# A hybrid decoder layer on eight cores: own tokens reordered, seven sigmoid buffers, memory loads first, fewer gathered rows, and masks added to the logits by TensorE

### What does this kernel compute?

```python
h = rms_norm(x)
pool, q, k, v, qi, ki, wi, xq, gates = split(h @ w_in)       # w_in: 2048 x 10052
A = pool_out(causal averages over 2, 4, 8, 16 tokens of pool)
q, k, qi, ki = rotary(...)                                   # q, k normalised per head
score = sum_h relu(qi_h . ki) * wi_h                         # the indexer, causal
idx = top_k(score, 256)
B = softmax(q . k[idx] / sqrt(128)) @ v[idx] @ w_attn_out
C = cross attention of xq (4 heads) into rms_norm(mem)       # 256 memory rows
x = x + (sig(gA) * A + sig(gB) * B + sig(gC) * C) @ w_o
h2 = rms_norm(x)
g = argmax(h2 @ w_group); e1, e2 = top2(experts of group g)
x = x + sum over e1, e2 of w_e * (silu(h2 @ Wg_e) * (h2 @ Wu_e)) @ Wd_e
```

### What was edited?

1. Own tokens: the angles of all eight tiles are computed at once at the start, the first two sine tables follow at the start and the other six in the last steps; evictions come before the norms of later tiles.
2. Keys: seven sigmoid buffers in place of three, and ScalarE takes part of the counting from query tile 4 on instead of from tile 6.
3. Attention: the stored mask is -1e30 or 0 instead of 0 or 1; TensorE adds it to the logits in PSUM by a matmul with the identity, and VectorE's multiply and its buffers are gone.
4. Cross attention: the memory rows are loaded first, the normalised tokens after the memory weights, and the pooling weights early into the same buffer; casts are moved between stages and at most two are under way at once.
5. Experts: the weights of the first two are loaded during the router, list entries without a token are skipped by the gather, and the six gather buffers are zeroed first.

```diff
-    CASTS_ATTN = min(3 * NE, CASTS_TAIL + 10)
-    CASTS_CROSS = min(3 * NE, CASTS_ATTN + 4)
-    CASTS_POOL = min(3 * NE, CASTS_CROSS + 4)
+    CASTS_ATTN = min(3 * NE, CASTS_TAIL + 8)
+    CASTS_CROSS = min(3 * NE, CASTS_ATTN + 6)
+    CASTS_POOL = min(3 * NE, CASTS_CROSS + 2)
     NGATE = 3 * KC * len(NTC)
-    SHARED = max(1, NS - 2)
+    SHARED = max(1, NS - 4)
...
     def cast(e, q):
         x, m = q // 3, q % 3
-        if q >= 4:
-            e.wait_ge(sem["cast%d" % (q % 4)], 16 * (q // 4))
+        if q >= 2:
+            e.wait_ge(sem["cast%d" % ((q - 2) % 4)], 16 * ((q - 2) // 4 + 1))
...
+        NT0 = min(2, NTB)
+        table_of = lambda n: n - 6 + NT0 if n >= 6 and n - 6 + NT0 < NTB else -1
...
+            angles()
+            table(0)
             norm(0)
             norm(1)
+            if NT0 > 1:
+                table(1)
             evict_xT(0)
             for n in range(NI + 3):
+                if n + 1 < NI:
+                    evict_xT(n + 1)
                 if n + 2 < NI:
                     norm(n + 2)
-                if n + 1 < NI:
-                    evict_xT(n + 1)
-                if n < NTB:
-                    table(n)
                 if real(n - 3):
                     qi_out(n - 3)
                 if real(n - 1):
                     head_scale(n - 1)
-                if real(n):
-                    angles(n)
+                if table_of(n) >= 0:
+                    table(table_of(n))
...
-        sgt = [warea[:, 16384 + 1024 * i:17408 + 1024 * i].bitcast(F32) for i in range(3)]
+        sgt = [warea[:, 16384 + 1024 * i:17408 + 1024 * i].bitcast(F32) for i in range(3)] + [tab[i][:].rearrange("p t c -> p (t c)")[:, 512 * h:512 * (h + 1)] for i in range(2) for h in range(2)]
+        NSG = len(sgt)
...
-                if u >= 3:
-                    e.wait_ge(sem["g_st%d" % (u % 3)], 16 * (u // 3))
-                e.activation(out=sgt[u % 3][:, 0:w], in_=psKV[u % 3][:, 0:w], func=AF.Sigmoid, bias=bgT[:, br * 16 + j:br * 16 + j + 1], scale=1.0).then_inc(sem["g_sig"], 1)
+                if u >= NSG:
+                    e.wait_ge(sem["g_st%d" % (u % NSG)], 16 * (u // NSG))
+                e.activation(out=sgt[u % NSG][:, 0:w], in_=psKV[u % 3][:, 0:w], func=AF.Sigmoid, bias=bgT[:, br * 16 + j:br * 16 + j + 1], scale=1.0).then_inc(sem["g_sig"], 1)
...
-                v.tensor_scalar(mb[q % 3][:], sm[:, p * 1024:(p + 1) * 1024], lo[:, 0:1], None, op0=ALU.is_ge).then_inc(sem["k_mask"], 1)
+                v.tensor_scalar(mb[q % 3][:], sm[:, p * 1024:(p + 1) * 1024], lo[:, 0:1], NEG, op0=ALU.is_lt, op1=ALU.mult).then_inc(sem["k_mask"], 1)
...
+                if h == 0 and c == 0:
+                    e.wait_ge(sem["c_mTe"], fills_before(w + 1))
+                e.matmul(psL[u % 3][:, 0:n], lhsT=KTb[w % 2][:, c, h, :], rhs=qT[:, h, q0:q0 + n], start=True, stop=False)
+                e.matmul(psL[u % 3][:, 0:n], lhsT=identb[:], rhs=mkb[w % 2][:, c, j0:GS, :].rearrange("p j t -> p (j t)"), start=False, stop=True).then_inc(sem["c_log"], 1)
...
+                e.wait_ge(sem["c_exp"], u + 1)
                 j0 = j0_of(G, b)
                 for j in range(j0, GS):
-                    ins = e.matmul(out_ps(x % 2, j), lhsT=pm[u % 3][:, j, :], rhs=Vb[w % 2][:, c, h, :], start=(c == 0 and j in (j0, 3)), stop=(c == 7), skip_group_check=True)
+                    ins = e.matmul(out_ps(x % 2, j), lhsT=pT[u % 3][:, j, :], rhs=Vb[w % 2][:, c, h, :], start=(c == 0 and j in (j0, 3)), stop=(c == 7), skip_group_check=True)
...
-                    e.wait_ge(sem["c_mul"], u - 2)
+                    e.wait_ge(sem["c_pv"], u - 2)
...
+                if w >= 2:
+                    v.wait_ge(sem["c_log"], 48 * (w - 1))
+                v.tensor_copy(mkb[w % 2][:, :, j, :], psX[:, :].rearrange("p (c t) -> p c t", c=8)).then_inc(sem["c_mTe"], 1)
...
-                v.tensor_tensor(out=pm[u % 3][:, j0:GS, :], in0=pT[u % 3][:, j0:GS, :], in1=mkb[w % 2][:, j0:GS, c, :], op=ALU.mult).then_inc(sem["c_mul"], 1)
-                if c == 2 and 6 * w + h >= 1:
+                if c == 2 and (h or (w and blocks[w - 1][0] == G)):
...
+                e.dma_start(out=mt[i][:], in_=mem[i * 128:(i + 1) * 128, :]).then_inc(sem["x_m%d" % i], 16)
             e.dma_start(out=gmem[:], in_=gmem_d[:, :]).then_inc(sem["x_c"], 16)
             e.dma_start(out=gxq[:], in_=gxq_d[:, :]).then_inc(sem["x_c"], 16)
             e.dma_start(out=gxk[:], in_=gxk_d[:, :]).then_inc(sem["x_c"], 16)
-            for i in range(2):
-                e.dma_start(out=mt[i][:], in_=mem[i * 128:(i + 1) * 128, :]).then_inc(sem["x_m"], 16)
-            e.dma_start(out=hT[:], in_=hT_scr[:, :, :]).then_inc(sem["x_c"], 16)
+            e.wait_ge(sem["x_wkv"], 32)
+            e.dma_start(out=hT[:], in_=hT_scr[:, :, :]).then_inc(sem["x_hT"], 16)
             e.dma_start(out=attnT, in_=aT_scr[:, :, :]).then_inc(sem["x_aT"], 16)
...
+            e.wait_ge(sem["x_mm"], 2)
+            for q in range(2):
+                e.dma_start(out=wbuf[:, 6144 * q:6144 * (q + 1)], in_=w_up[:, 6144 * q:6144 * (q + 1)]).then_inc(sem["wup"], 16)
             for q in range(CASTS_ATTN, CASTS_CROSS):
+                e.wait_ge(sem["x_oev"], 1 + 4 * (NS - 1) * (q - CASTS_ATTN) // (CASTS_CROSS - CASTS_ATTN))
                 cast(e, q)
...
+            e.wait_ge(sem["o_mm"], 4 * NS)
+            for i in range(4):
+                e.wait_ge(sem["cast%d" % i], 32)
+            for x in range(2):
+                for m in range(3):
+                    e.dma_start(out=We[x][:, m, :], in_=wtab[m][x * 128:(x + 1) * 128, :]).then_inc(sem["we%s%d" % ("ggd"[m], x)], 16)
             e.wait_ge(sem["o_sc"], 32 * NS)
...
+            rows_end = e.to_reg(NOWN - 1)
+
             def gather(t):
                 kind, x = slots[tiles[t][0]]
                 if kind == "o" and x == 0:
@@ -1985,8 +2000,10 @@
                 if t >= 6:
                     e.wait_ge(sem["e_T"], 2 * (t - 5))
                 e.indirect_dma_start(out=hg[t % 6][:], out_offset=None, in_=h2_scr[:, :],
-                                     in_offset=bass.IndirectOffsetOnAxis(ap=entry(t)[:, 0:1], axis=0)).then_inc(sem["e_h%d" % (t % 6)], 16)
-
+                                     in_offset=bass.IndirectOffsetOnAxis(ap=entry(t)[:, 0:1], axis=0),
+                                     bounds_check=rows_end, oob_is_err=False).then_inc(sem["e_h%d" % (t % 6)], 16)
+
+            e.wait_ge(sem["e_z"], 6)
...
+            for i in range(6):
+                v.memset(hg[i][:], 0.0).then_inc(sem["e_z"], 1)
...
+    wbig = sb(stD, "wbig", [128, 2 * 24576], BF16)
+    mergedT = wbig[:, 0:KC * NOWN].rearrange("p (k t) -> p k t", k=KC)
+    Wo = wbig[:, KC * NOWN:KC * NOWN + 4 * KC * 512].rearrange("p (g k c) -> p g k c", g=4, k=KC)
+    We = [wbig[:, 24576 * i:24576 * (i + 1)].rearrange("p (m c) -> p m c", m=3) for i in range(2)]
```

More of the change, by code:

```diff
@@ L181, in stage_own @@
         rs = [sb(st, "rs%d" % i, [128, 1]) for i in range(2)]
-        ang = [sb(st, "ang%d" % i, [128, 384]) for i in range(2)]
-        angi = [sb(st, "angi%d" % i, [128, 192], I32) for i in range(2)]
-        cs = [sb(st, "cs%d" % i, [128, 192]) for i in range(2)]
+        cs = sb(st, "cs", [128, NS, 192])
         tang = sb(st, "tang", [128, 8, 128])
@@ L223, in load, with store_table @@
                 e.dma_start(out=xt[g % 2][:], in_=x_own[g * 128:(g + 1) * 128, :]).then_inc(sem["a_x%d" % (g % 2)], 16)
+            def store_table(q):
+                e.wait_ge(sem["a_ts"], q + 1)
+                e.dma_start(out=tab_scr[q, :, :], in_=tang[:].rearrange("p t c -> p (t c)")).then_inc(sem["a_tst"], 16)
             for g in range(min(3, NI)):
                 load(g)
-            for n in range(NI):
+            for q in range(NT0):
+                store_table(q)
+            for n in range(NI + 3):
                 if n + 3 < NI:
                     load(n + 3)
-                e.wait_ge(sem["a_xT0"], n + 1)
-                e.wait_ge(sem["a_xT1"], n + 1)
-                e.dma_start(out=hT_scr[:, :, n * 128:(n + 1) * 128], in_=xT[n % 2][:]).then_inc(sem["a_h%d" % (n % 2)], 16)
-                if n < NTB:
-                    e.wait_ge(sem["a_ts"], n + 1)
-                    e.dma_start(out=tab_scr[n, :, :], in_=tang[:].rearrange("p t c -> p (t c)")).then_inc(sem["a_tst"], 16)
+                if n < NI:
+                    e.wait_ge(sem["a_xT0"], n + 1)
+                    e.wait_ge(sem["a_xT1"], n + 1)
+                    e.dma_start(out=hT_scr[:, :, n * 128:(n + 1) * 128], in_=xT[n % 2][:]).then_inc(sem["a_h%d" % (n % 2)], 16)
+                if table_of(n) >= 0:
+                    store_table(table_of(n))
             for i in range(2):
@@ L348, in weights @@
                     e.dma_start(out=wst[kc % 2][:], in_=w_kv[:, (kc + 2) * 1600:(kc + 3) * 1600]).then_inc(sem["a_w%d" % (kc % 2)], 16)
+            e.wait_ge(sem["a_ang"], 1)
```

(86 more changed lines are left out.)

68 lines of the change are left out of this document (26 added, 42 removed).

### Where does the old version spend its time?

One profiled execution on the slowest core, in us unless ns is written; L12 is line 12 of the kernel. 1 busy time (PEld: TensorE's weight loads), 2 busy tenths in 40 slices (PEclk: granted clock), 3 DMA queues, 4 the chain that ended last, 5 costly groups with the idle time before them and its releaser, 6 DMA issues. The chain is left out here.

```text
span 4226.9 us, 56116 instructions; the slowest of 8 cores (4106.2 to 4226.9 us)
## 1 busy us (share of the span) xinstructions
PE 2743.2 (65%) x17960; PEld 1523.7 (36%) x17960; DVE 1818.8 (43%) x2993; ACT 1357.2 (32%) x2938; POOL 959.8 (23%) x990
## 2 busy tenths in 40 slices
PE   2334888878887577874165672244778936765887
PEld 1222444434343232321033341122334525544565
DVE  2562236748696924536654562111463221111222
ACT  2442343443434213534575682121100101111222
POOL 0334566556564300000000000000110030111132
PEclk8666999989998789987587895676788858888899
DMA  6323555555454674770365456706696239999964
GB/s 152 107 80 74 114 109 112 107 110 114 102 109 96 135 172 101 157 159 25 112 155 129 116 152 123 135 0 100 132 241 185 90 104 277 250 265 263 258 132 89
DMA packets 143389, 574.99 MB, mean 136 GB/s; under 512 B 47120, under 2 KB 68752, under 8 KB 117264
## 3 DMA queue, kind: packets, MB, share of 16 engines
q0 software_dynamic: 43312, 259.90, 35.4%
q1 hardware_dynamic: 62304, 240.31, 18.0%
q10 hardware_dynamic: 37488, 71.19, 4.7%
HBM read 707.02 MB, written 231.24 MB: 222 GB/s over the span
## 5 line engine op out<-in xcount | busy, mean ns | idle before, releaser
L644 PE MATMUL p_psKV<-s_warea,s_xarea 128*128 128x512 bf16 x3072 | 722.9, 394 | 0.0
L902 DVE TENSOR_SCALAR_CACHE_REDUCE s_cjunk<-s_sm,s_mid 128x4096 uint8<-128x4096 f32 (+6 forms) x120 | 481.2, 4010 | 13.5 <-DVE s_mid L905 0.5
L644 PEld LDWEIGHTS p_psKV<-s_warea,s_xarea 128*128 128x128 bf16 x3072 | 303.7, 101 | 367.4 <-issue 57.9
L1181 ACT ACTIVATE s_pT<-p_psL,s_ssk 128x512 bf16<-128x512 f32 (+3 forms) x576 | 312.2, 579 | 136.6 <-PE p_psL L1109 121.2
L1236 DVE TENSOR_TENSOR s_pm<-s_pT,s_mkb 128x512 bf16<-128x512 bf16 (+3 forms) x576 | 203.2, 357 | 160.3 <-ACT s_pT L1181 116.3
L1122 PE MATMUL p_psO<-s_Vb,s_pm 128*128 128x132 bf16 x1728 | 202.0, 227 | 96.5 <-DVE s_pm L1236 85.8
L685 PE MATMUL p_psKV<-s_warea 128*128 128x512 bf16 x768 | 185.2, 403 | 85.4 <-ACT s_warea L802 45.0
L2024 PE MATMUL p_psHT<-s_identb,s_hg 128*128 128x128 bf16 x704 | 58.6, 244 | 228.4 <-DMA s_hg<-h_scr,s_idx 211.3
L875 DVE SCALAR_TENSOR_TENSOR s_sm<-s_rh,s_sgn,s_sm 128x512 f32<-128x512 f32 x216 | 195.4, 905 | 23.7 <-ACT s_rh L783 1.3
L1122 PEld LDWEIGHTS p_psO<-s_Vb,s_pm 128*128 128x128 bf16 x1728 | 117.8, 99 | 223.7 <-issue 214.3
L1109 PE MATMUL p_psL<-s_qT,s_KTb 128*128 128x512 bf16 (+3 forms) x576 | 198.0, 346 | 0.1
(11 more groups left out here) (329 smaller groups left out, 4808.2 us busy)
## 6 DMA issues: line engine op xcount, KB each, us to landing
wtab<-w_exp POOLq DMA_DIRECT2D x48, 2048.0 KB, 18.3
s_We<-wtab SPq DMA_DIRECT2D x48, 2048.0 KB, 26.2
s_xarea<-xT_all POOLq DMA_DIRECT2D x64, 512.0 KB, 8.1
sg_scr<-s_warea ACTq DMA_DIRECT2D x96, 256.0 KB, 2.2
s_sg<-sg_scr SPq DMA_DIRECT2D x32, 768.0 KB, 9.9
s_Vb<-V_scr SPq DMA_DIRECT2D x12, 1584.0 KB, 13.8
s_KTb<-KT_scr SPq DMA_DIRECT2D x12, 1536.0 KB, 9.4
s_wst<-w_kv ACTq DMA_DIRECT2D x16, 800.0 KB, 4.5
```

The costliest lines, as they stand in the source:

```text
L644: ins = e.matmul(psKV[c][:, :], lhsT=xT[t % 4][:, kc, :], rhs=WA[:, kc, c * 512:(c + 1) * 512], start=(kc == 0), stop=(kc == KC - 1))
L902: step(v.tensor_scalar(cjunk[:, 0:A], sm[:, 0:A], mid[:, 0:1], None, op0=ALU.is_ge, op1=ALU.add, accum_out=cnt[:, it:it + 1]))
L1181: e.activation(out=pT[u % 3][:, j0:GS, :].rearrange("p j t -> p (j t)"), in_=psL[u % 3][:, 0:128 * (GS - j0)], func=AF.Exp, scale=ssk[:, 8 ...
```

### How long did it take before?

| | |
|---|---|
| median of 3 runs | 4230.44 us (4222.92 to 4236.64) |
| the profiled execution | 4228.52 us |
| its span, slowest core | 4226.9 us (cores 4106.2 to 4226.9) |
| PE busy | 2743.2 us (65%) |
| DVE busy | 1818.8 us (43%) |
| ACT busy | 1357.2 us (32%) |
| POOL busy | 959.8 us (23%) |
| 3072 matmuls of 512 columns in the key projection (L644) | 722.9 us of PE, 0.235 us each |
| mean DMA rate | 136 GB/s |

### What was expected?

No single engine was taken to bound the kernel; each stage had its own limit. Stage gains summed to 350 us, less 20 us for transfers that meet: 4230 - 330 = 3900 us, range 3800 to 4040 us.

### Did it help?

Run time went down by 3.6%.

The kernel after takes 4087.62 us as a median of 4 runs (4066.38 to 4285.8), against 4233.54 us of before (median of 4). Some runs of the programs here show one die or both at a lower granted clock and are some per cent longer, and comparisons leave them out. The ratio is 0.9641, with a 95% interval from 0.9595 to 0.9687, so the change gains about 152 us (4233.54 x 0.0359) and the kernel ends near 4082 us.

A forecast was written before the change was run, and what follows sets the result against it.

The forecast's parts named there:

- 20 us go to transfers that now meet.: Whole kernel: a deduction of 20 us from the 350 us summed by stage, for transfers that now meet.
- four casts moved elsewhere: Cross attention: loading memory first and moving four casts elsewhere were together to give 80 us.
- The experts, 45 us for 12 MB loaded early and 25 us for skipped rows,: Expert stage, bound by transfers: two experts' weights moved into the window ahead give 45 us, skipped gather rows another 25 us.
- The gates, 100 us.: Gates: seven sigmoid buffers remove most of ScalarE's 156.1 us wait for stores; weights and casts share the queues, so 100 us.
- Own tokens, 45 us, came to 14.: Own tokens: moving table arguments and angles out of the tile chain gives back less than half of 141 us: 45 us.
- The attention, 25 us, came to 55.: Attention: VectorE's multiply leaves the loop, a 0.235 us matmul enters; full units go from 0.86 to about 0.78 us: 25 us.
- Cross attention and pooling, 110 us,: Cross attention and pooling: memory first and four casts elsewhere give 80 us, the early pooling weights 30 us.
- The search after the gates: Search of the last query tile, after the gates with TensorE idle: keeps its slots and stays, so no gain.

### Why was the prediction wrong?

The prediction was 3900 us, with a range of 3800 to 4040, and the kernel takes about 4082. The direction was right; of 330 us forecast, 152 came. The main cause of what was gained is two loops that were freed: the attention without VectorE's multiply, which is 45 us (putting the multiply back took the stage from 426.5 to 471.9 us and the kernel from 0.9641 to 0.9745 of before), and the gates with seven sigmoid buffers, which is 57 us (in the kernel before, the buffers alone took the gates from 493.5 to 436.7 us and the kernel to 0.9847 of before). A third part, the loads of cross attention and pooling, took those stages from 414 to 331 us.

The main cause of what was missing is transfers in places that the forecast took to be free, and waits of ScalarE that were read as time of the kernel. The steps, of which the first three missed by 47 to 58 us each:

- *"20 us go to transfers that now meet."* Transfers took back 76 us, in two places. With three casts in the merge in place of one, that stage, whose transfer engines are busy 0.98 of the time, grew from 191.2 to 229.7 us. And cross attention's last cast was still under way when its computing ended: the next stage began 0.8 to 0.9 us after that cast had landed, and the stretch between the stages grew from 0.7 to 38.6 us. With the casts shared out as before, the merge took 197.1 us, the stretch 5.5 us, and the kernel 4015.4 and 3999.3 us. The forecast spoke of four casts moved elsewhere and did not ask where "elsewhere" was and what bounded it there. By the diff cross attention has six casts in place of four, issued later in the stage, and pooling two in place of four, so the two stages together lost none.
- *The experts, 45 us for 12 MB loaded early and 25 us for skipped rows,* came to 12 us. The second term fits, though no run isolates it: experts 2 to 16 took 494 us in place of 523. The first was wrong in kind, not in size: with those loads put back, the kernel took 0.9638 of before, against 0.9641. The bytes moved out of a saturated stage, but the next load waits for the first expert's buffer, so the transfer engines had a share of 0.26 in the first 55 us in place of 0.99. Zeroing six gather buffers stands ahead of the first gather too: six times 1.76 us on VectorE with 0.38 us between, about 13 us, a cost that the forecast left out.
- *The gates, 100 us.* The mechanism was right and the term too large. It was read from ScalarE's wait of 156.1 us for stores, and not from TensorE, which had waited for ScalarE 104.4 us and waits 56.5 us now. The gain was 53 us.
- *Own tokens, 45 us, came to 14.* The angles and the first table now stand ahead of the first norm, and TensorE starts at 66.7 us in place of 50.0 us. The last tables are not hidden either: in the window in which they are made TensorE works 10.77 us of 80. No run takes this part alone.
- *The attention, 25 us, came to 55.* The 25 us were counted for the units with all 512 query columns, at 0.86 us before and 0.78 us after. Those units gained about 24 us, 0.90 us each before and 0.82 us after with all waits (288 units in 259.5 and 236.0 us). The size came out partly by luck: while TensorE does not stop a unit takes 0.66 us, as the mask matmul costs its 0.21 us only, but TensorE waits 4.3 to 7.9 us for masks in each of four blocks, and its clock falls then. That wait was in no step; with the masks loaded first the stage fell from 426.5 to 407.8 us. The units with 384 to 128 query columns, put at nothing, gained the larger part, 32 us: in the second half their blocks took 32.9, 27.4 and 23.9 us before and 25.9, 21.7 and 17.3 us after. About 10 of the 55 us are not the multiply's (the stage with it put back took 471.9 us, not 481.9); what else differs there is the casts.
- *Cross attention and pooling, 110 us,* came to 83 us ahead of the empty stretch. How that splits between the order of the loads, the early pooling weights and the casts was not tried.
- The search after the gates kept its slots, as forecast: TensorE is idle there for about 130 us in both kernels.

The Trainium skill states in "DMA: Bandwidth & Descriptors" (Queues, rings and completion order) that each transfer engine goes round the queues for which it has work, packet by packet. The trace agrees as far as it goes, though no run here shows the order of packets: on one core of the kernel after, a cast lands in 12 to 21 us in the attention and in 40 to 43 us in the merge, where it shares the engines with the stage's own loads. Two casts under way at once share them as well, 32 and 38 us at the end of cross attention.

### What carries over to other kernels?

Work that is moved off a path has to be followed to the place where it lands: ask what bounds that stage, and whether the stage's end will wait for it. A transfer in flight at the end of a stage is part of that stage's length. Read a gain from the wait of the engine that sets the pace, not from the longest wait of an engine that it feeds; and a load made earlier gains only if the one behind it can start earlier as well.

### What did the runs show of the hardware?

- The end of a stage waits for casts that GpSimd has issued, though the kernel's code has no wait for the last one there: in three kernels (after, with the casts as before, with the masks first) pooling began 0.8 to 0.9 us after the last cast of cross attention landed, on all 24 cores. Computing had ended up to 51.5 us earlier. What holds the stage's end is not shown.
- A row that the indirect gather skips leaves the number of packets as it is, but fewer bytes are moved. The software queue in the expert stage (packets, MB, share of the transfer engines), before and then after:

```profile
q0 software_dynamic: 18240, 69.25, 43.5%
```

```profile
q0 software_dynamic: 18240, 54.58, 38.9%
```

Their number is the same; the packets under 512 B rose from 7744 to 11232, and 14.67 MB (69.25 - 54.58) are not moved.
- A mask added in PSUM by a 512-column matmul costs 0.21 us where TensorE runs without a pause at a granted clock of 1.00, its level of 2.4 GHz.
- In the attention with the masks loaded first, on one core: in the two blocks in which TensorE waited 1.3 and 2.3 us for masks its granted clock stayed at 1.00; in the next two, in which it waited 8.5 and 6.2 us, the mean of the block was 0.88 and 0.92.
